# Shift and scale computed as two rows and turned on the chip, and first loads of two stages moved into the stages ahead of them

## What was changed

In input_products the w_ada blocks are loaded in two halves each, each block ahead of the row tiles that follow it. The two columns of silu(c) become the weights, and 512 columns of w_ada move, so that a block of shift and scale comes out as two rows in PSUM; VectorE copies them out and TensorE turns them into columns with four small transposes for each block. The identity, keys and queries of attention get tiles that live through both stages and are loaded from the end of input_products; the attention's values come in one load and are waited for at the fourth step. The activations, gates and values of the first four keys of expert_sums are loaded from the last slices of expert_scores. Tiles were placed anew for this.

```diff
-                sp.dma_start(k[:, 0:2], ctx_rows[:, :, 0:D]).then_inc(ctx_loaded, 16)
-                sp.dma_start(ident[:], d["ident"]).then_inc(ctx_loaded, 16)
-                sp.dma_start(k[:, 2:4], own_rows[:, 0:2, 0:D]).then_inc(kv_loaded, 16)
-                sp.dma_start(k[:, 4:KT], own_rows[:, 2:TT, 0:D]).then_inc(own_loaded, 16)
-                sp.dma_start(q[:], d["q"].rearrange("(t p) n -> p t n", p=P)).then_inc(q_loaded, 16)
                 sp.dma_start(lam4[:], d["lambda4"].to_broadcast([P, 4 * DH])).then_inc(small_loaded, 16)
                 sp.dma_start(gs[:], over_partitions(d["subln_g"])).then_inc(small_loaded, 16)
-                sp.dma_start(v[:, 0:2], ctx_rows[:, :, D:2 * D]).then_inc(v_loaded, 16)
-                sp.dma_start(v[:, 2:KT], own_rows[:, :, D:2 * D]).then_inc(v_loaded, 16)
+                sp.dma_start(v[:], d["kv"].rearrange("(t p) n -> p t n", p=P)[:, :, D:2 * D]).then_inc(v_loaded, 16)
...
-                pe.wait_ge(ctx_loaded, 32)
+                pe.wait_ge(keys_kept, 32)
                 for n, (what, i) in enumerate(order):
-                    if (what, i) == ("k", 0):
-                        pe.wait_ge(kv_loaded, 16)
-                    elif (what, i) == ("k", 2):
-                        pe.wait_ge(own_loaded, 16)
-                    elif (what, i) == ("q", 0):
-                        pe.wait_ge(q_loaded, 16)
+                    if (what, i) == ("q", 0):
+                        pe.wait_ge(queries_kept, 16)
...
-                pe.wait_ge(v_loaded, 32)
...
+                    if n == 3:
+                        pe.wait_ge(v_loaded, 16)
...
-                load_rows(2)
-                load_rows(3)
                 for n in range(AB):
-                    sp.dma_start(ada[:, n], w_ada[:, :, n * W:(n + 1) * W]).then_inc(a_loaded[n], 16)
-                    if n < 2:
-                        load_rows(4 + n)
-                        load_rows(n)
+                    for u in range(2):
+                        half = slice(u * KD // 2, (u + 1) * KD // 2)
+                        sp.dma_start(ada[n // 2][:, n % 2, half], w_ada[:, half, n * W:(n + 1) * W]).then_inc(a_loaded[n], 16)
+                    if n < 3:
+                        load_rows(row_order[2 * n])
+                        load_rows(row_order[2 * n + 1])
...
+                        if n == NB * KD - 1:
+                            sp.wait_ge(unit_done, before[14])
+                            for slot in range(RING):
+                                sp.wait_ge(stored[slot], 16 * (stored_before[10] // RING))
+                            sp.dma_start(kept[2][:], d["ident"]).then_inc(kept_loaded[0], 16)
+                            sp.dma_start(kept[1][:], d["kv"].rearrange("(t p) n -> p t n", p=P)[:, :, 0:D]).then_inc(kept_loaded[0], 16)
+                            sp.dma_start(kept[0][:], d["q"].rearrange("(t p) n -> p t n", p=P)).then_inc(kept_loaded[1], 16)
...
-                    pe.wait_ge(a_loaded[n], 16)
-                    for j in range(4 * n, 4 * n + 4):
-                        for k in range(KD):
-                            mm = pe.matmul(acc[:, 7, 2 * j:2 * j + 2], ada[:, n, k, (j % 4) * P:(j % 4 + 1) * P], cs[:, k, :],
-                                           start=(k == 0), stop=(k == KD - 1))
+                    pe.wait_ge(a_loaded[n], 32)
+                    if n >= 2:
+                        pe.wait_ge(mod_out, n - 1)
+                    for k in range(KD):
+                        mm = pe.matmul(acc[0:2, 4 + n % 2, :], cs[:, k, :], ada[n // 2][:, n % 2, k, :], start=(k == 0),
+                                       stop=(k == KD - 1))
                     mm.then_inc(mod_summed, 1)
 
-                pe.wait_ge(c_loaded, 64)
-                pe.wait_ge(silu_done, 1)
-                for n, i in enumerate(row_order):
+                def turn_mod(n):
+
+                    pe.wait_ge(mod_out, n + 1)
+                    for j in range(4):
+                        mm = pe.transpose(acc[:, 7, 2 * (4 * n + j):2 * (4 * n + j) + 2], modr[:, n, j * P:(j + 1) * P], ident[0:2, 0:2])
+                    mm.then_inc(mod_turned, 1)
+
+                def turn_rows(n):
+
                     pe.wait_ge(row_scaled, n + 1)
                     if n >= 2:
                         pe.wait_ge(row_out, n - 1)
                     for k in range(KD):
-                        mm = pe.transpose(row_turn(n)[:, k, :], rows[:, i, k * P:(k + 1) * P], ident[:])
+                        mm = pe.transpose(row_turn(n)[:, k, :], rows[:, row_order[n], k * P:(k + 1) * P], ident[:])
                     mm.then_inc(row_turned, 1)
-                    if n in (1, 3):
-                        sum_mod(n // 2)
-                for n in (2, 3):
+
+                pe.wait_ge(c_loaded, 64)
+                pe.wait_ge(silu_done, 1)
+                for n in range(AB):
                     sum_mod(n)
+                    if n < 3:
+                        turn_rows(2 * n)
+                        turn_rows(2 * n + 1)
+                        turn_mod(n)
+                turn_mod(AB - 1)
...
-                for n, i in enumerate(row_order):
-                    dve.wait_ge(row_turned, n + 1)
-                    dve.tensor_copy(xT[:, :, i * P:(i + 1) * P], row_turn(n)).then_inc(row_out, 1)
-                dve.wait_ge(mod_summed, AB)
+                for m in range(AB):
+                    dve.wait_ge(mod_summed, m + 1)
+                    dve.tensor_copy(modr[:, m], acc[0:2, 4 + m % 2, :]).then_inc(mod_out, 1)
+                    if m < 3:
+                        for n in (2 * m, 2 * m + 1):
+                            i = row_order[n]
+                            dve.wait_ge(row_turned, n + 1)
+                            dve.tensor_copy(xT[:, :, i * P:(i + 1) * P], row_turn(n)).then_inc(row_out, 1)
+                dve.wait_ge(mod_turned, AB)
...
+def load_keys(sp, d, tiles, first, u, loaded):
+
+    keys = bass.ds(first, GI)
+    v, e, g = tiles
+    sp.dma_start(e[:, u], d["act"].rearrange("i j t -> j i t")[:, keys, :]).then_inc(loaded[0], 16)
+    sp.dma_start(g[:, u], d["G"].rearrange("r j i t -> j r i t")[:, :, keys, :]).then_inc(loaded[1], 16)
+    sp.dma_start(v[:, u], d["peer_v"].rearrange("(i j) n -> j i n", j=NK)[:, keys, :]).then_inc(loaded[2], 16)
...
+                    if n + SLOTS == NK:
+                        sp.wait_ge(bank_done, 2 * (GROUPS + GR))
+                        sp.wait_ge(g0_stored, 16 * (LOOPS + 1))
+                        sp.wait_ge(g1_stored, 16 * (LOOPS + 1))
+                        for slot in range(SLOTS):
+                            sp.wait_ge(h_stored[slot], 16)
+                        load_keys(sp, d, keyed, 0, 0, (first[0], first[0], first[1]))
...
-                load(0, 0)
+                    load_keys(sp, d, (vt, ge, gt), first, u, (e_loaded[u], e_loaded[u], v_loaded[u]))
+
                 load(GI, 1)
+                sp.wait_ge(ready[0], 32)
+                sp.sem_inc(e_loaded[0], 32)
+                sp.wait_ge(ready[1], 16)
+                sp.sem_inc(v_loaded[0], 16)
```

More of the change, by code:

```diff
@@ L34 @@
 SEM_BASE = 120
+KEPT_BASE = 102
 @contextmanager
@@ L242, in _, with diff_attention @@
                     transpose_out(pe, TT, lambda i: x[:, i], x_done, ident, acc, copied, turned)
-def diff_attention(nc, d, split):
+def diff_attention(nc, d, split, kept, kept_loaded):
     VH = 8
@@ L250, in diff_attention @@
     N = VH * TT
-    with phase(nc, "ctx_loaded", "kv_loaded", "q_loaded", "small_loaded", "turn_ready", "turned", "turn_copied",
-               "lam_summed", "lam_exp", "turn_out", "own_loaded", "v_loaded", "scores_done", "max_done", "exp_done",
+    with phase(nc, "small_loaded", "turned", "turn_copied",
+               "lam_summed", "lam_exp", "turn_out", "v_loaded", "scores_done", "max_done", "exp_done",
                "probs_done", "probs_turned", "probs_copied", "o_done", "o_copied", "squared", "rooted", "rows_done",
                "o_turned", "o_hi", "o_out", "pool_steps", "dve_steps") as (
-            ctx_loaded, kv_loaded, q_loaded, small_loaded, turn_ready, turned, turn_copied, lam_summed, lam_exp,
-            turn_out, own_loaded, v_loaded, scores_done, max_done, exp_done, probs_done, probs_turned, probs_copied,
+            small_loaded, turned, turn_copied, lam_summed, lam_exp,
+            turn_out, v_loaded, scores_done, max_done, exp_done, probs_done, probs_turned, probs_copied,
             o_done, o_copied, squared, rooted, rows_done, o_turned, o_hi, o_out, pool_steps,
@@ L259, in diff_attention @@
         sb, ps = tensors(nc, ctx)
-        q = sb("at_q", [P, TT, D])
-        k = sb("at_k", [P, KT, D])
+        q, k, ident = kept
+        keys_kept, queries_kept = kept_loaded
+        hold = sb("at_hold", [P, (TT + KT) * D + P])
         v = sb("at_v", [P, KT, D])
@@ L266, in diff_attention @@
         lam = sb("at_lam", [P, 8])
-        ident = sb("at_ident", [P, P])
         gs = sb("at_gs", [P, P])
@@ L279, in diff_attention @@
```

(67 more changed lines are left out.)

## The program it belongs to

```python
mod = silu(c) @ w_ada + b_ada                  # 1024 -> 6 * 1024
sh1, sc1, gt1, sh2, sc2, gt2 = split(mod, 6)   # the same for c_ctx
h = rmsnorm(x, g_pre_mix) * (1 + sc1) + sh1    # 512 tokens; hc: 256 context tokens
q, k, v, z, gl = split_proj(h @ w_in)
k_all, v_all = concat([kc, k]), concat([vc, v])
a = softmax(q1 @ k1.T) - lam * softmax(q2 @ k2.T)
o = a @ v_all                                  # then mixing, output product
# PEER: 128 x 128 experts, per token 8 heads x 16 chosen
act = gelu(h2 @ peer_u.T)
y = (act * G) @ peer_v                         # G: gates of the chosen experts
```

## The kernel as it stood

| what | value |
|---|---|
| median of 3 runs | 4042.16 us |
| profiled execution: its own time, span | 4039.26 us, 4037.5 us |
| TensorE busy | 3638.7 us, 90% of the span |
| VectorE, ScalarE busy | 58%, 37% |
| 48 to 88 us: TensorE busy, clock, DMA share | 39.98 of 40.00 us, 1.00, 0.00 |
| 511 to 523 us: TensorE busy, clock, DMA share | 1.09 of 12.00 us, 0.71, 0.72 |
| 1590 to 1615 us: TensorE busy, clock, DMA share | 0.79 of 25.00 us, 0.59, 0.83 |
| 1700 to 2139 us: TensorE busy, clock, DMA share | 439.00 of 439.00 us, 1.00, 0.94 |

### Its profile

How to read it: one execution, slowest core, us unless ns; L and a number is a source line. 1 busy time by engine, 2 the same in 40 slices (tenths; PEclk the granted TensorE clock), 3 DMA queues, 4 the chain that set the end, 5 groups by cost and what they waited for, 6 DMA issues and landing times. The chain is left out here.

```text
span 4037.5 us, 60973 instructions
## 1 busy us (share of the span) xinstructions
PE 3638.7 (90%) x23405; PEld 2986.6 (74%) x23405; DVE 2354.5 (58%) x3603; ACT 1485.8 (37%) x2431; POOL 1346.7 (33%) x831
## 2 busy tenths in 40 slices
PE   7999978999989997999995997996999972889999
PEld 7878856779989997888883446993888831668887
DVE  1832157417998876888885564337566027555652
ACT  2312246325538982333331331212355111433540
POOL 1724400425784334532220002214344410422443
PEclk9999989999999998999997998997899986678999
DMA  5724320626678888999994332103233271023331
GB/s 188 255 79 136 102 97 3 233 89 197 223 240 315 314 319 345 350 371 353 355 330 147 106 124 90 42 13 123 69 94 94 89 158 43 1 96 84 94 113 64
DMA packets 377760, 659.69 MB, mean 163 GB/s; under 512 B 24488, under 2 KB 236201, under 8 KB 374357
## 3 DMA queue, kind: packets, MB, share of 16 engines
q1 hardware_dynamic: 331692, 483.43, 37.1%
q0 software_dynamic: 36864, 134.23, 8.8%
q10 hardware_dynamic: 9000, 39.21, 2.5%
HBM read 556.60 MB, written 100.19 MB: 163 GB/s over the span
## 5 line engine op out<-in xcount | busy, mean ns | idle before, releaser
L93 PE MATMUL ex_hb<-wb_x_hi,ex_uh 128*128 128x384 f32 x1024 | 350.7, 342 | 22.0 <-POOL ex_ul L1740 22.0
L2311 POOL TENSOR_TENSOR pf_wl<-pf_raw,pf_wh 128x2048 fp32r<-128x2048 f32 x48 | 221.2, 4609 | 394.0 <-ACT pf_wh L2258 394.0
L94 PE MATMUL ex_hb<-wb_x_lo,ex_uh 128*128 128x384 f32 x1024 | 344.8, 337 | 0.0
L95 PE MATMUL ex_hb<-wb_x_hi,ex_ul 128*128 128x384 f32 x1024 | 344.4, 336 | 0.0
L93 PE MATMUL es_ob<-es_vh,es_ah 128*128 128x512 f32 x768 | 299.7, 390 | 24.4 <-DVE es_al L2031 24.4
L93 PE MATMUL pf_acc<-wb_x_hi,pf_wh 128*128 128x512 f32 (+2 forms) x768 | 301.9, 393 | 4.7 <-DVE wb_x_lo L2353 4.7
L94 PE MATMUL pf_acc<-wb_x_lo,pf_wh 128*128 128x512 f32 (+2 forms) x768 | 301.4, 393 | 0.0
L95 PE MATMUL pf_acc<-wb_x_hi,pf_wl 128*128 128x512 f32 (+2 forms) x768 | 301.3, 392 | 0.0
L94 PE MATMUL es_ob<-es_vl,es_ah 128*128 128x512 f32 x768 | 299.3, 390 | 0.0
L95 PE MATMUL es_ob<-es_vh,es_al 128*128 128x512 f32 x768 | 299.2, 390 | 0.0
L2013 POOL DMA_INDIRECT es_near<-in_peer_v,wb_picked x128 | 169.6, 1325 | 364.7 <-DVE wb_po L2034 342.2
(11 more groups left out here) (509 smaller groups left out, 9376.9 us busy)
## 6 DMA issues: line engine op xcount, KB each, us to landing
ex_u<-in_uT SPq DMA_DIRECT2D x128, 512.0 KB, 4.7
es_v<-in_peer_v SPq DMA_DIRECT2D x32, 2048.0 KB, 17.0
pf_raw<-in_w_up SPq DMA_DIRECT2D x88, 512.0 KB, 5.0
ip_raw<-in_w_in SPq DMA_DIRECT2D x112, 256.0 KB, 4.3
scratch_act<-ex_ge SPq DMA_DIRECT2D x128, 192.0 KB, 4.9
scratch_G<-eg_gates ACTq DMA_DIRECT2D x12, 2048.0 KB, 9.5
es_ge<-scratch_act SPq DMA_DIRECT2D x32, 768.0 KB, 6.5
es_g<-scratch_G SPq DMA_DIRECT2D x32, 768.0 KB, 10.0
```

The costliest lines, as they stand in the source:

```text
L93: pe.matmul(out, left[0], right[0], start=start, stop=False)
L94: pe.matmul(out, left[0], right[1], start=False, stop=False)
L95: return pe.matmul(out, left[1], right[0], start=False, stop=stop)
L2311: pool.tensor_tensor(wl[:, u], raw[:, u], wh[:, u].bitcast(F32), ALU.subtract).then_inc(w_lo, 1)
```

## Expected

Outside the three stretches it took TensorE to bind (busy throughout), with DMA engines 94 to 99% busy. 31 + 12 + 15 = 58 us off 4042 gave 3984; it predicted 3985 us, 8 in 10 between 3963 and 4009.

## Timing with the edit

The kernel now needs 1.2% less time.

After the change the kernel took 3993.81 us (median of 4, 3988.53 to 4000.56), before it 4045.06 us (median of 4 beside it): ratio 0.9884, 95% interval 0.9847 to 0.9921, 51 us by the medians and by the interval 32 to 62.

What follows compares the result with a forecast made beforehand.

Steps and rivals of the forecast that it cites:

- Start of the first stage: Shift and scale sums: 32 wide products take 27 to 29 us in place of 55; first product near 61, gain 31 us.
- the other case: First stage: wide products run at the half clock, 1.7 us each, and the 31 us are gone.
- Weights ahead of the rows: Start of the first stage: with the first weights ahead of the rows, TensorE can begin near 17 us.
- Attention: Start of attention: waits for keys, queries and values shrink, boundary and last turned tile stay; gain 12 us.
- Expert values: Start of expert sums: with the first four keys in place, the first product comes near 1600, not 1615.23; gain 15 us.
- a late second load: Expert sums: DMA engines are 94 to 99% busy, so some gain may be given back; not in the sum.
- its unfavourable case: Whole kernel: half-clock wide products and 32 DMA-bound rounds 1 us longer give about 4047; stores delayed behind early loads, 4055 us.

## Looking back

### Why the prediction was right, and where it was not

The forecast was 3985 us, 58 us below 4042; the measured change is 51 us (ratio 0.9884), from 4045.06 to 3993.81. The number was good. Of its three terms the one for attention held, the one for the first stage came out by luck, and the one for the expert values was twice what it measured.

**Start of the first stage, forecast 31 us, measured 29.6 (first product at 91.88 and 62.27 us): right size, wrong reason.** This is the main cause of the outcome, 29.6 of the 51.8 us gained up to the first product of the expert sums, and it is TensorE's clock. Before the change TensorE was busy without a gap from 26.76 to 87.98 us and all its 256 weight loads took 332 to 337 ns; the same loads take 192 ns at the higher clock. With 512 moving columns the stretch ran at the higher clock from about 23.5 us on: a record every 0.44 us, 16 transposes in 1.97 us instead of 3.65. With the sums put back to columns and all else as changed, the granted clock fell from 1.00 to 0.50 within 2 us while TensorE stayed busy on them, rose again at two later points, and the first product came at 78.59 us. At one clock the two forms cost the same: at the lower, 54.7 us wide and 54.6 as columns; at the higher, 28.1 and 30.3. So the form, which is worth 27.5 of the 29.6 us, matters by the clock it runs at; why the clock holds under one form and falls under the other, no run shows.

The forecast took the wide form to be less work. It took a 128-column transpose at 0.228 us, from a stretch where the clock column reads 1.00, and scaled it by four to 0.85 to 0.91 us for a wide product. That transpose had run at the lower clock; at the higher one it takes 0.123 us (1.97/16). It also counted records before (256) and products after (32), where a product is two records. A wide product takes 0.88 us at the higher clock, nearly twice four such transposes, and 1.71 at the lower. The price hit because an error of two in the clock met an error of nearly two in the scaling, and that is luck. The forecast did name the other case, 1.7 us each at half the clock and the 31 us gone, and that price was right; it gave no reason for choosing between the two. The sum of the step has more errors that cancel: TensorE began at 19.0 us instead of 17 and was on the wide products 30.1 us instead of 28, the first of them at the lower clock; the row transposes took 5.9 us instead of 11; and the small transposes with the wait before the last of them, 2.2 us, were not in it.

The Trainium skill, TensorE: Matmul & The Clock Gate, Part 1, says that "the default state is throttled, and activity releases the throttle". The trace of the change agrees, with the first wide records every 0.85 us and the later ones every 0.44; the trace before does not, as 61 us without a gap did not release it, and there the measurement decides. The Trainium skill, TensorE: Matmul & The Clock Gate, Part 1, warns in its trace caveats that the clock events of a trace have been observed to be unreliable. The trace before agrees: the column read 1.00 beside 333 ns loads.

**Weights ahead of the rows: 2.1 us.** The forecast had TensorE begin near 17 us; it began at 19.02. With the old order of loads and the two-row sums the first product came at 64.36 us, so of the 29.6 us the order is worth 2.1, where two other traces with the same first stage as the change differ by 0.8.

**Attention, forecast 12 us, measured 12.5.** From the last product of the stage to the first score it took 32.46 us before and 20.01 after. The three DMA waits (10.90, 1.76 and 4.92 us) became 4.51 us of boundary and 1.41 us for the last turned tile. The values, now needed three steps later, landed at 499 us, before the first score at 500.71. This term rests on the two traces; no kernel was run with these loads alone put back.

**Expert values, forecast 15 us, measured 7.3: the step that failed.** The start of the sums did come 14.9 us closer (24.7 to 9.8 us after the last product of the scores). The forecast priced nothing against it. It looked for a loss in the sums, from a late second load; they took 525.4 us against 523.7. Stores delayed behind the early loads it named only in its unfavourable case, at 8 us and outside the sum, and this is what came: the loss was in the tail of the scores, 7.6 us. The 2 MB load held SyncE's queue for 15.70 us at full DMA engines (the median of that load's 32 issues is 2.99), the activation stores stood behind it, ScalarE waited 11.93 us, and TensorE idled 4.77 us and came back at the lower clock. With that load cut into four, each behind a store, the scores took 674.9 us instead of 682.3, as long as before the change (674.7). Without the early load they took 673.2 us, and the gap to the sums was 24.2 us again: the early load as it stands is worth 5.3 us by these traces, and 11.9 in four pieces. The times of the whole kernels cannot tell the two apart (ratio 0.988 with the pieces, 0.9884 without).

The Trainium skill, Perfetto Trace Analysis, DMA Instruction — HWDGE (DVE, Sync), says that the time reported for an issue ends once its descriptors are made and the issuing engine is free, and not with the transfer. The trace agrees: 15.70 us of issue and 25.9 us to landing.

**Sum.** 29.6 + 12.5 + 7.3 and 2.5 us of small differences between are 51.8 us at the first product of the sums (rounded terms). Of the distance to the forecast 58, the expert step lost 7.7 us and the start 1.4; attention and the small differences gave 3 back. The 51 us of the medians have an interval of 32 to 62, so they confirm the size and not the terms.

### To carry to other kernels

A TensorE that reads as fully busy can be at half its clock. Compare the duration of one kind of weight load with that of the same kind elsewhere in the trace before scaling a product's price from a row; the clock column need not show it (here it read 1.00 beside loads of 333 ns). When a load is moved into the tail of the stage ahead, look at what stands behind it in the same queue and whether the DMA engines have room there: a small store that frees a buffer belongs ahead of the large load, or between its pieces.

### What was not expected of the hardware

- The same two-column products ran at both clocks in one kernel: with weights first the clock stood at 1.00 at 38 to 40 us, at 52 to 54 us and around 66 us, and at 0.50 in between, each rise close behind 16 row transposes. With twelve wide products among the columns of the kernel before it rose at both groups of 16 transposes too (near 48.8 and 69 us). The kernel before has the same transposes at 40.27 and 57.23 us, and its weight loads stayed at 333 ns. Why it rose in two kernels and not in the third is open.
- Twelve wide products among the columns of the kernel before did not hold the clock up: 108.17 us to the first product, 16.3 more than without them.
- With the 2 MB load cut into four, the issue of one 192 KB store still took 14.15 us behind two loads of 768 KB when the DMA engines were full, where 0.43 us is its median.
